# Delta rule: key and query products kept by the direction that meets a chunk first

### What is the reference?

```python
m = jnp.where(strict, jnp.einsum('nbhik,nbhjk->nbhij', kb, kc) * decay, 0.0)
a_mat = m + jnp.eye(CHUNK, dtype=f32)
sol = lax.linalg.triangular_solve(a_mat, rhs, left_side=True, lower=True, unit_diagonal=True)
u, w = sol[..., :dv], sol[..., dv:]
qk = jnp.where(tri, jnp.einsum('nbhik,nbhjk->nbhij', qc, kc) * decay, 0.0)
...
v_new = u_i - jnp.einsum('bhck,bhkv->bhcv', w_i, s)
o = jnp.einsum('bhck,bhkv->bhcv', qg_i, s) + jnp.einsum('bhij,bhjv->bhiv', qk_i, v_new)
s = s * gl_i[..., None, None] + jnp.einsum('bhck,bhcv->bhkv', kg_i, v_new)
...
o_f, s_f = gdn_chunked(q, k, v, g[:, :, 0], beta[:, :, 0], s0_fwd)
o_b, s_b = gdn_chunked(fl(q), fl(k), fl(v), fl(g[:, :, 1]), fl(beta[:, :, 1]), s0_bwd)
```

### Which lines change?

Direction 0 at steps 10 to 17 visits places that direction 1 visited at steps 9 to 2, and the other way round (MEET = 10). For steps 1 to 9 ScalarE now also copies bank B to a new tile `kr`, and SP stores `qr` and `kr` in DRAM (`keep`). For steps 10 to 17 TensorE computes neither `keys` nor `scores`; SP loads `kr` and `qr` instead (`fetch`), VectorE reads `kr` in place of bank B, and ScalarE doesn't copy to `qr`. TensorE's order in a half with such a new chunk is `half_met`; `half_apart` is the old one. `state` of the old chunk stands one level earlier in it. VectorE writes decay x beta back into `dec`, and `dq` is gone. The loop over steps 2 to 15 becomes one over 2 to 7, straight code for 8 and 9, and one over 10 to 15. The chunk loads stay as they are.

```diff
@@ -1301,6 +1301,8 @@
...
     LOADS = 5 * 16
+    MEET = POS // 2
+    KEPT = 2 * 16
     HALF = P // 2
@@ -1311,14 +1313,14 @@
...
-        dec, vn, qr, mn = map(two, ("dec", "vn", "qr", "mn"))
+        dec, vn, qr, mn, kr = map(two, ("dec", "vn", "qr", "mn", "kr"))
         gh, gl = two("gth", F32R), two("gtl", F32R)
-        sb, dq, mt, tm, qk, qg, ke, kg, rb, st = map(two, ("sb", "dq", "mt", "tm", "qk", "qg", "ke", "kgd", "rb", "st"))
+        sb, mt, tm, qk, qg, ke, kg, rb, st = map(two, ("sb", "mt", "tm", "qk", "qg", "ke", "kgd", "rb", "st"))
         pm = [sbuf(nc, c, f"pm{d}", [P, H * HALF + WIDE - HALF]) for d in range(2)]
...
         names = ("ld0 ld1 gt mat exp sb dq kk mt qkp qkr qkv t0 me u0 vt pb pe pc vu t5 t5e um ke kg qg "
-                 "ks r vp vn op su sup oe st0 st1 z aft held").split()
+                 "ks r vp vn op su sup oe st0 st1 z aft held krc kst lkq").split()
         s = [sems(nc, c, f"dr{d}", " ".join(names)) for d in range(2)]
@@ -1347,16 +1349,25 @@
...
-            def both(n, u):
-                half((0, n, u), (1, n - 1, 1 - u) if not isinstance(n, int) or n > 0 else None, (1, n, u))
-                half((1, n, u), (0, n, u), (0, n + 1, 1 - u) if not isinstance(n, int) or n < STEPS - 1 else None)
+            def both(n, u, met, next_met):
+                half((0, n, u), (1, n - 1, 1 - u) if not isinstance(n, int) or n > 0 else None, (1, n, u), met, met)
+                half((1, n, u), (0, n, u), (0, n + 1, 1 - u) if not isinstance(n, int) or n < STEPS - 1 else None, met, next_met)
             for n in range(2):
-                both(n, n)
-            with eng.Fori(1, STEPS // 2 - 1) as i:
+                both(n, n, False, False)
+            with eng.Fori(1, MEET // 2 - 1) as i:
                 for u in range(2):
-                    both(2 * i + u, u)
+                    both(2 * i + u, u, False, False)
+            for n in range(MEET - 2, MEET):
+                both(n, n % 2, False, n == MEET - 1)
+            with eng.Fori(MEET // 2, STEPS // 2 - 1) as i:
+                for u in range(2):
+                    both(2 * i + u, u, True, True)
             for n in range(STEPS - 2, STEPS):
-                both(n, n % 2)
+                both(n, n % 2, True, True)
+        def fetched(eng, d, n):
+            eng.wait_ge(s[d].lkq, n * KEPT - (MEET - 1) * KEPT)
@@ -1383,6 +1394,24 @@
...
                     sp.dma_start(g.o_d[d, at], ob[d][u][:]).then_inc((s[d].st0, s[d].st1)[u], 16)
+                def keep(d, n, at):
+                    sp.wait_ge(s[d].qkr, n + 1)
+                    sp.dma_start(g.qk_d[at], qr[d][:]).then_inc(s[d].kst, 16)
+                    sp.wait_ge(s[d].krc, n)
+                    sp.dma_start(g.kk_d[at], kr[d][:]).then_inc(s[d].kst, 16)
+                def fetch(d, n, at):
+                    for other in range(2):
+                        sp.wait_ge(s[other].kst, KEPT * (MEET - 1))
+                    sp.wait_ge(s[d].mt, n)
+                    sp.dma_start(kr[d][:], g.kk_d[at]).then_inc(s[d].lkq, 16)
+                    sp.wait_ge(s[d].qkv, n)
+                    sp.dma_start(qr[d][:], g.qk_d[at]).then_inc(s[d].lkq, 16)
+                def turn_over(d, n, u):
+                    sp.wait_ge(s[d].sup, n + 1)
+                    load(d, place(nc.sync, d, n + 2), u)
+                    store(d, n, place(nc.sync, d, n), u)
                 for u in range(2):
@@ -1390,16 +1419,29 @@
...
                 sp.dma_start(g.w0, g.w_gates[0, :, 0]).then_inc(sn.w, 16)
-                with nc.sync.Fori(0, STEPS // 2 - 1) as i:
+                with nc.sync.Fori(0, MEET // 2 - 1) as i:
                     for u in range(2):
                         for d in range(2):
-                            here, ahead = nc.sync.snap(pos(d, 2 * i + u)), nc.sync.snap(pos(d, 2 * i + u + 2))
-                            sp.wait_ge(s[d].sup, 2 * i + u + 1)
-                            load(d, ahead, u)
-                            store(d, 2 * i + u, here, u)
+                            turn_over(d, 2 * i + u, u)
+                            keep(d, 2 * i + u + 1, place(nc.sync, d, 2 * i + u + 1))
+                for d in range(2):
+                    turn_over(d, MEET - 2, 0)
+                    keep(d, MEET - 1, pos(d, MEET - 1))
+                fetch(0, MEET, pos(0, MEET))
+                turn_over(0, MEET - 1, 1)
+                fetch(1, MEET, pos(1, MEET))
+                turn_over(1, MEET - 1, 1)
+                fetch(0, MEET + 1, pos(0, MEET + 1))
+                with nc.sync.Fori(MEET // 2, STEPS // 2 - 1) as i:
+                    for u in range(2):
+                        for d in range(2):
+                            turn_over(d, 2 * i + u, u)
+                            fetch(1 - d, 2 * i + u + 1 + d, place(nc.sync, 1 - d, 2 * i + u + 1 + d))
                 for u in range(2):
...
                         store(d, STEPS - 2 + u, pos(d, STEPS - 2 + u), u)
+                        if u == 0 and d == 0:
+                            fetch(1, STEPS - 1, pos(1, STEPS - 1))
                 for d in range(2):
@@ -1421,7 +1463,7 @@
...
-                def head(d, n, u):
+                def head(d, n, u, met=False):
                     q = s[d]
@@ -1433,15 +1475,18 @@
...
                     tt(kg[d][:], lkt[d][u][:], col(g.esb, d, at), ALU.mult).then_inc(q.kg, 1)
-                    pool.wait_ge(q.qkr, n + 1)
+                    if met:
+                        fetched(pool, d, n)
+                    else:
+                        pool.wait_ge(q.qkr, n + 1)
                     pool.wait_ge(q.dq, n + 1)
-                    tt(qk[d][:], qr[d][:], dq[d][:], ALU.mult).then_inc(q.qkv, 1)
-
-                def half(cur, old, new):
+                    tt(qk[d][:], qr[d][:], dec[d][:], ALU.mult).then_inc(q.qkv, 1)
+                def half(cur, old, new, met, next_met):
                     if old:
...
                     if new:
-                        head(*new)
+                        head(*new, next_met)
                 head(0, 0, 0)
@@ -1452,14 +1497,20 @@
...
                     act.wait_ge(q.mat, n + 1)
-                    wait(act, q.dq, n)
+                    wait(act, q.mt, n)
+                    wait(act, q.qkv, n)
                     a(dec[d][:], D_[:], ACT.Exp).then_inc(q.exp, 1)
...
                     wait(act, q.qkv, n)
+                    if not isinstance(n, int) or n > 1:
+                        act.wait_ge(q.kst, n * KEPT - KEPT)
                     a(qr[d][:], C_[:], ACT.Copy).then_inc(q.qkr, 1)
+                    if not isinstance(n, int) or n > 0:
+                        act.wait_ge(q.kk, n + 1)
+                        a(kr[d][:], B[:], ACT.Copy).then_inc(q.krc, 1)
@@ -1513,7 +1564,7 @@
...
                     partial(d, n, 5)
-                    if new:
+                    if new and not next_met:
                         raw_scores(*new)
@@ -1554,11 +1605,14 @@
...
-                def second(d, n, u, lev):
+                def second(d, n, u, lev, met=False):
                     q, (A, B, C_, D_) = s[d], bank[d]
...
                     if lev == 1:
-                        pe.wait_ge(q.qkr, n + 1)
+                        if met:
+                            pe.wait_ge(q.oe, n)
+                        else:
+                            pe.wait_ge(q.qkr, n + 1)
                         wait(pe, q.z, 2)
@@ -1640,17 +1694,21 @@
...
-                def turn_m(d, n, u):
+                def turn_m(d, n, u, met=False):
                     q, (A, B, C_, D_) = s[d], bank[d]
+                    if met:
+                        pe.wait_ge(q.t5e, n)
+                    elif not isinstance(n, int) or n > 0:
+                        pe.wait_ge(q.krc, n)
                     pe.wait_ge(q.mt, n + 1)
...
-                def half(cur, old, new):
+                def half_apart(cur, old, new, met):
                     d, n, u = cur
...
                         values(*old, (0, 1, 2))
-                    second(d, n, u, 1)
+                    second(d, n, u, 1, met)
                     if old:
@@ -1689,6 +1747,40 @@
...
+                def half_met(cur, old, new, met):
+                    d, n, u = cur
+                    first(d, n, u, 1)
+                    values(*old, (0, 1, 2))
+                    second(d, n, u, 1, met)
+                    values(*old, (3,))
+                    from_state(*old, (0, 1))
+                    first(d, n, u, 2)
+                    from_state(*old, (2, 3))
+                    from_chunk(*old, (0,))
+                    second(d, n, u, 2)
+                    from_chunk(*old, (1, 2, 3))
+                    first(d, n, u, 3)
+                    state(*old, (0, 1))
+                    second(d, n, u, 3)
+                    if new:
+                        exponents(*new)
+                    first(d, n, u, 4)
+                    state(*old, (2, 3))
+                    second(d, n, u, 4)
+                    first(d, n, u, 5)
```

(26 more changed lines are left out.)

### What does the profiler show before the change?

The page is one execution under the profiler, slowest core; times in us unless marked ns, Lnnn a source line. Parts: engine busy times, 40 slices in busy tenths (PEclk is TensorE's granted clock), DMA queues, the critical chain, the costliest instruction groups (busy, mean ns, idle before and its releaser), DMA issues. The chain is left out here.

```text
span 4288.3 us, 57786 instructions
## 1 busy us (share of the span) xinstructions
PE 3989.0 (93%) x20052; PEld 3067.2 (72%) x20052; DVE 2372.8 (55%) x3119; ACT 1525.9 (36%) x2467; POOL 777.7 (18%) x698
## 2 busy tenths in 40 slices
PE   8999999999989999999899999899059999999998
PEld 3444446456769999998678778788048888888886
DVE  5555410356646666664443534354866777777774
ACT  5333311225632222222342424222124444444442
POOL 3887100011113333332000000000100010101000
PEclk9999999999989999998999999999579999999999
DMA  7334241011132222221434434243137676667673
GB/s 302 87 110 116 72 115 34 16 59 36 25 136 69 79 73 73 77 84 64 165 99 170 160 102 155 81 158 137 74 123 215 215 216 211 215 209 215 203 218 94
DMA packets 234600, 542.97 MB, mean 127 GB/s; under 512 B 35163, under 2 KB 95867, under 8 KB 231803
## 3 DMA queue, kind: packets, MB, share of 16 engines
q1 hardware_dynamic: 202380, 426.69, 30.8%
q0 software_dynamic: 32112, 114.84, 9.1%
HBM read 439.95 MB, written 99.55 MB: 126 GB/s over the span
## 5 line engine op out<-in xcount | busy, mean ns | idle before, releaser
L2679 DVE TENSOR_TENSOR sb_we_low<-sb_we,sb_we_high 128x1024 fp32r<-128x1024 f32 x377 | 458.4, 1223 | 127.2 <-ACT sb_we_high L2631 127.2
L2631 ACT ACTIVATE sb_we_high<-sb_we 128x1024 fp32r<-128x1024 f32 x377 | 392.2, 1048 | 147.8 <-PE ey L2606 147.8
L307 PE MATMUL p_ps<-sb_hT,sb_ring 128*128 128x512 f32 (+1 forms) x960 | 377.6, 551 | 1.8 <-ACT sb_raw L450 1.8
L2111 DVE TENSOR_TENSOR sb_wm_low<-sb_wm,sb_wm_high 128x1024 fp32r<-128x1024 f32 x127 | 155.3, 1223 | 396.9 <-ACT sb_wm_high L2024 396.9
L2588 PE MATMUL eg<-sb_xe_parts,sb_we_high 128*128 128x512 f32 x1024 | 372.7, 397 | 1.6 <-DVE sb_xe_parts L2674 1.6
L2588 PE MATMUL eu<-sb_xe_parts,sb_we_high 128*128 128x512 f32 x1024 | 370.7, 394 | 0.0
L1966 PE MATMUL pg<-sb_hb_high,sb_wm_high 128*128 128x512 f32 x768 | 304.9, 397 | 18.2 <-DVE sb_wm_low L2111 12.9
L307 PEld LDWEIGHTS p_ps<-sb_hT,sb_ring 128*128 128x128 f32 x960 | 182.6, 191 | 188.5 <-issue 180.8
L1967 PE MATMUL pg<-sb_hb_low,sb_wm_high 128*128 128x512 f32 x768 | 301.2, 392 | 0.0
L1968 PE MATMUL pg<-sb_hb_high,sb_wm_low 128*128 128x512 f32 x768 | 301.1, 392 | 0.0
L2587 PE MATMUL eg<-sb_xe_parts,sb_we_low 128*128 128x256 f32 x896 | 252.4, 282 | 0.0
(11 more groups left out here) (410 smaller groups left out, 8557.4 us busy)
## 6 DMA issues: line engine op xcount, KB each, us to landing
sb_we<-in_w_ex SPq DMA_DIRECT2D x384, 512.0 KB, 4.3
sb_wm<-in_w_gates SPq DMA_DIRECT2D x96, 512.0 KB, 3.7
sb_wrow<-in_w_mod_row POOLq DMA_DIRECT2D x64, 256.0 KB, 3.5
sb_wm<-in_w_br SPq DMA_DIRECT2D x32, 512.0 KB, 4.4
sb_ring<-in_w_ch POOLq DMA_DIRECT2D x19, 512.0 KB, 3.5
sb_eg<-eg_d SPq DMA_DIRECT2D x36, 256.0 KB, 3.9
sb_lk<-k_d SPq DMA_DIRECT2D x36, 256.0 KB, 4.4
sb_lq<-q_d SPq DMA_DIRECT2D x36, 256.0 KB, 4.7
```

The source lines that it names most:

```text
L307: last = nc.tensor.matmul(ps[:, b % BANKS, 0:wd], w[:, kind, k], g.hT[:, k, t0:t0 + wd], start=(k == 0), stop=(k == KD - 1))
L2111: v.tensor_tensor(wl[n], w[n], wh[n], ALU.subtract).then_inc(s.wl, 1)
L2631: nc.scalar.activation(wh[:, n % CUT], w[:, n % RAW], ACT.Copy).then_inc(s.wh, 1)
L2679: v.tensor_tensor(wl[:, n % CUT], w[:, n % RAW], wh[:, n % CUT], ALU.subtract).then_inc(s.wl, 1)
```

### What were the times without the change?

| | |
|---|---|
| median of 3 runs | 4283.18 us (4278.94 to 4286.04) |
| profiled execution, its own time | 4289.86 us |
| its span | 4288.3 us |
| TensorE busy, share of the span | 3989.0 us, 93% |
| VectorE, ScalarE, GpSimd busy | 55%, 36%, 18% |
| mean granted TensorE clock | 0.965 of full speed |

### Faster or slower?

The kernel needs nearly the same time, 0.19% more.

The changed kernel takes 4290.77 us (median of 19 runs, 4283.31 to 4300.27), the kernel before 4282.35 (19 runs, 4278.94 to 4288.56). The ratio is 1.0019, 95% interval 1.0013 to 1.0026: slower by 0.19%. The forecast was 4289, or 6.0 us more than its 4283.2 for the kernel before; the medians here lie 8.4 us apart.

A forecast was written before the change was run, and what follows sets the result against it. The prediction took the delta stage's dependency chain, not TensorE's 98% busy time, as the bound. Its terms, 0 - 1.0 (loop) + 7.0 (two clock falls) = +6.0 us on 4283.2, gave 4289, range 4279 to 4315.

The forecast's parts named there:

- the chain: Delta stage: six dependent levels set each half's 20.27 us, so removing 28.3 us of TensorE work saves 0.
- the loop's term: Delta stage's step loop: six iterations of four halves instead of seven, 1.0 us less.
- the clock falls: Halves without keys and scores, bare from `second` 4 to `second` 5: two falls to 1.2 GHz at 3.5 us, +7.0.
- ScalarE's copy: Halves computing products for steps 1 to 9: one extra 0.60 us copy from PSUM fits a gap, cost 0.
- VectorE's product from SBUF: VectorE reading `kr` from SBUF in place of bank B: taken as 0.69 us, the same as from PSUM.
- SP's queue: Two more issues a half, near 1349.9 and 1350.4; only the next half's loads queue behind, 16 us later.
- the fetches: Loads of stored products: last arrives near 1357.8, `kr` needed at 1363.4; cover 5.6 us, cost 0.
- the meeting point: Step 9's products, stored then fetched: land near 1363, level with the need; taken as 0, possibly 1 to 3 us once.
- The rule of long idle gaps: Clock in converted halves: only long idle gaps lower it; longest about 0.9 us, so no fall and 4282.
- The rival with falls in many converted halves: Clock falls between `second` 4 and `second` 5, 3.5 us each; eight give 4310, sixteen 4338. Chance 0.41.
- TensorE's load: Rival, delta stage: TensorE's 98% busy is the bound, so 16 x 1.77 us go, giving 4254. Chance 0.06.
- late fetches: Rival: fetches past 13.5 us delay VectorE's `mt`; 2 us late each costs 32 us, giving 4314. Chance 0.03.

The follow-up runs named there:

- the fifth experiment: Kernel before with only the split loop (2 to 7, straight 8 and 9, 10 to 15) and 32 unread matmuls in TensorE's idle time: 4277.57 us, ratio 0.9985.
- the first: Changed kernel with 32 small unread matmuls in TensorE's idle time before the experts, moving its later code: 4280.47 us, ratio 0.9993.
- the ninth experiment: Changed kernel with 32 small unread matmuls in TensorE's idle time and 16 spare head products in the last half: 4278.93 us, ratio 0.9987.
- pads 45 and 50: Kernel before with 45 or 50 small unread matmuls in TensorE's idle time, moving its later code: 4282.98 us (ratio 1.0002) and 4293.04 us (1.0024).
- sixth: Kernel before, code otherwise unmoved by padding, with 16 spare unread head products in the last half: 4276.47 us, ratio 0.9983.
- fourth: Changed kernel with 32 unread matmuls in idle time and TensorE's old order, keys and scores computed but unread: 4277.56 us, ratio 0.9989.
- the seventh experiment: Kernel before with 50 small unread matmuls in TensorE's idle time, moving its later code: 4293.04 us, ratio 1.0024.
- the third: Kernel before with 32 small unread matmuls in TensorE's idle time, moving its later code: 4283.97 us, ratio 0.9999.
- the eighth: Kernel before with 45 small unread matmuls in TensorE's idle time, moving its later code: 4282.98 us, ratio 1.0002.
- the second: Kernel before with 47 small unread matmuls in TensorE's idle time, moving its later code: 4286.37 us, ratio 1.0004.

### Why was the prediction right, and where it was not?

The number was right, 4289 for 4290.77, and that is luck: of its working the chain and the loop's term are confirmed, but two terms that I did not have, the last half and the code's place, together come near to the amount by which a third, the clock falls, was too big. As a difference to the kernel before, +6.0 was forecast and +8.4 measured.

- **TensorE's work is hidden behind the chain, 0 us.** Right. The gaps of a converted half are those of before, with 28 us more work the kernel is no slower, and 60 us less don't speed it up.
- **ScalarE's copy, VectorE's product from SBUF, SP's queue, the fetches, 0 us.** Right. The fetch of `kr` lands in 5.3 us and no engine waits for it. VectorE's product takes 0.69 as before (691 ns). At the meeting point the first fetch is issued at 1662.8, and `mt` starts at 1669.9 without a wait.
- **The loop, -1.0 us.** Right: 695.2 for 696.2 us in the fifth experiment.
- **Clock falls in converted halves, +7.0 us from two falls.** The right mechanism and the right place, between `first` 5 and `second` 5, but too large. The profiled execution has one fall, and so have the first and the ninth experiment, at 1672.5 to 1675.0, in the first converted half. It costs 1.2 us, not 3.5. My price came from the first half of the stage, where the clock stayed low for some 10 us; here it was back after 3.4, so what was mis-sized is the length of a fall, not its cost per us (3.5 / 10.2 = 0.34, 1.2 / 3.4 = 0.35). What sets the length is not shown: the fall in the last half of the kernel before lasts 20.5 us in one execution and 3.4 in another. The rule of long idle gaps that the prediction cites, by which there would be no fall, does not hold here: in the half that led up to this fall, weight loading was never idle for more than 0.82 us at a time. The "only" in that sentence is the prediction's own.
- **Missing: the last half.** I took its time at 1.2 GHz as given. In the changed kernel the clock held there, -4.8 us in that half alone (20.2 for 25.0) against the profiled execution of before, and -2.0 against those with pads 45 and 50. The fifth and sixth experiments reach the same by the loop's shape and by filling. All four profiled executions with the new loop and an unfilled last half keep the clock (the changed kernel, the first, fourth and fifth experiments), and all five of the kernel before with or without a pad lose it. Why the shape decides it is not settled. In the five executions that lose it, the fall begins at the same place, 709.7 to 710.0 us after the first copy into `tm`. Counted from the first copy into `tm`, the half begins 1.0 us earlier in the fifth experiment, but 0.3 us later in the changed kernel; that kernel also runs its last half in `half_met`'s order, the fourth and fifth do not. The Trainium skill ("TensorE: Matmul & The Clock Gate", "What's actually happening") calls the monitor's window free-running, so when a bare stretch comes could count as well as how bare it is. The runs agree in so far as the same code falls for 3.4 us in one execution and 20.5 in another; they don't prove it.
- **Missing: code placement, +9.5 us.** I costed the new straight code as a loop iteration less and nothing else, and priced the delta stage alone. The same instructions move TensorE's expert loop, and there it is fetched again in every iteration. The first and the seventh experiment show it in both directions, with the third and the eighth as controls; the second missed the place. With -1.0, +1.2, -2.0 to -4.8 and +9.5 the parts come to +4.9 to +7.7 us, where the medians have +8.4.

The rival with falls in many converted halves is out, one in sixteen fell, and so are those with TensorE's load and late fetches. What made the kernel slower, the code's place, was none of the rivals.

### What carries over to other kernels?

An engine that is 98% busy need not be the bound: compare a gap between two links of the chain when it holds three fillers and when it holds two. Filler that the clock depends on is work too, and taking it out buys nothing where a chain sets the pace. Whoever changes the length of an engine's program should look at the instruction queue and at "issue" idle in every later loop, and measure once with the code moved, before the difference is put down to the edit. And a cost read from one profiled execution can be double what the next one shows; here the last half was.

### What did the runs show of the hardware that I had not expected?

**A long loop can be fetched again in every iteration, by its place alone.** One iteration of the expert loop is 137 us with 734 matmuls and 733 weight loads:

```profile
3299.00:3436.00 137.00, 137.00 (x734) 117.02 (x733) 99.42 (x132) 65.46 (x89) 10.77 (x8) 1.00 0.69 213
```

In the kernel before it makes no `q8` fetch between 3300 and 4100 us, nearly six iterations. At the bad place it makes 50 of 16.4 KB there, 8 or 9 in each iteration, and TensorE idles 11.3 us in 12 waits at the loop's branches. The edge is sharp: 8 instructions before the second experiment none, 12 after it all. The Trainium skill ("Runtime: NRT & Kernel Launch", "Instruction fetch mechanics") gives TensorE 128 KiB of instruction memory, refilled in 16 KiB blocks of 256 instructions, so eight blocks fit.
**Matmuls whose result nobody reads can pay.** Sixteen head products in one half made the kernel faster, ratio 0.9983, by keeping TensorE at 2.4 GHz.

**A clock fall in the same code lasts longer in one execution than in another.** In the last half of the kernel before it lasted 20.5 us in the profiled execution and 3.4 us with the pad of 45, which only moves later code.
